# The last stage of a hybrid decoder kernel: float32 products replaced by three float32r passes each

## What was changed

From the fifth w_out product on (`WHOLE = 4`), every weight unit is split on the chip. ScalarE copies it into a float32r tile (`wh`, six places), and VectorE, for every fourth unit GpSimd, subtracts that from the unit into a second float32r tile (`wl`). The moving rows are split likewise (`bh`/`bl` the branches, `mh`/`ml` the merged rows, `hh`/`hl` the normed rows, `vh`/`vl` the rows of the down projection). Each block product becomes three float32r matmuls, high by high, high by remainder and remainder by high. A unit's buffer is free for the next transfer when its split is done. The merged rows and V shrink to rings of 2 and 4 tiles.

```diff
+    WHOLE, PLACES, AHEAD, VROWS = 4, 6, 4, 4
+    SPLIT0 = unit_first[WHOLE]
...
-        gated, merged = sb("t_gated", [P, 2, 2, N]), sb("t_merged", [P, KD, N])
-        hn, yn, y = sb("t_hn", [P, KD, N]), sb("t_yn", [P, KD, ND]), sb("t_y", [P, KD, ND])
+        gated, merged = sb("t_gated", [P, 2, 2, N]), sb("t_merged", [P, 2, N])
+        yn, y = sb("t_yn", [P, KD, ND]), sb("t_y", [P, KD, ND])
...
-        U, Y, V = sb("t_U", [P, 2, UW]), sb("t_Y", [P, 2, N]), sb("t_V", [P, FT, ND])
+        U, Y, V = sb("t_U", [P, 2, UW]), sb("t_Y", [P, 2, N]), sb("t_V", [P, VROWS, ND])
         nps = ps[:, BANKS:BANKS + 2, :]
+        wh, wl = ([sb(f"t_{n}{i}", [P, KD, P], F32R) for i in range(PLACES)] for n in ("wh", "wl"))
+        bh, bl = (sb(f"t_{n}", [P, NY, N], F32R) for n in ("bh", "bl"))
+        mh, ml, hh, hl = (sb(f"t_{n}", [P, KD, N], F32R) for n in ("mh", "ml", "hh", "hl"))
+        vh, vl = (t[:, :, :].rearrange("p k n -> p (k n)")[:, 0:FT * ND].rearrange("p (k n) -> p k n", n=ND) for t in (bh, bl))
...
+        def split_done(eng, s):
+
+            if of_pool(s):
+                eng.wait_ge(w_lo_pool, (s - SPLIT0 + 1) // 4)
+            else:
+                eng.wait_ge(w_lo, s - SPLIT0 + 1 - (s - SPLIT0 + 1) // 4)
+
+        def remainder(eng, s):
+
+            at, n = (s - SPLIT0) % PLACES, units[s][3]
+            eng.wait_ge(w_hi, s - SPLIT0 + 1)
+            return eng.tensor_tensor(wl[at][:, 0:n, :], w[s % RAW][:, 0:n, :], wh[at][:, 0:n, :].bitcast(F32), ALU.subtract)
...
             def load(s):
-                if s >= RAW:
+                if s >= RAW and s - RAW < SPLIT0:
                     sp.wait_ge(used, s - RAW + 1)
+                elif s >= RAW:
+                    split_done(sp, s - RAW)
...
+            def three_products(out, s, ks, hi, lo, begins, ends):
+
+                at = (s - SPLIT0) % PLACES
+                for k in ks:
+                    for a, (l, r) in enumerate(((wh, hi), (wh, lo), (wl, hi))):
+                        ins = pe.matmul(out, l[at][:, k, :], r[:, k, :], start=begins and k == 0 and a == 0, stop=ends and k == ks[-1] and a == 2)
+                return ins
...
             for i in range(2, NPROD):
                 bank_free(pe, i)
                 if i == WO:
-                    pe.wait_ge(merged_done, KD)
+                    pe.wait_ge(m_lo, KD)
                 for s in range(unit_first[i], unit_first[i + 1]):
                     _, _, k, n, _, begins, ends = units[s]
+                    if i < WHOLE:
+                        pe.wait_ge(w_in[s % RAW], 16 * (s // RAW + 1))
+                        full_product(pe, place(i), w[s % RAW], branches[:, k:k + n, :], begins, ends).then_inc(used, 1)
+                        continue
+                    split_done(pe, s)
                     if i < WO:
-                        rows = branches[:, k:k + n, :]
+                        pe.wait_ge(b_lo, k // KD + 1)
+                        hi, lo = bh[:, k:k + n, :], bl[:, k:k + n, :]
                     elif i < UP:
-                        rows = merged
+                        hi, lo = mh, ml
                     elif i < DOWN:
-                        rows = hn
+                        hi, lo = hh, hl
                     else:
-                        pe.wait_ge(v_done, k + n)
-                        rows = V[:, k:k + n, :]
-
-                    pe.wait_ge(w_in[s % RAW], 16 * (s // RAW + 1))
+                        pe.wait_ge(v_lo, k + n)
+                        hi, lo = vh[:, k:k + n, :], vl[:, k:k + n, :]
                     if i == UP:
-                        pe.wait_ge(weighted, KD - 1)
-                        full_product(pe, place(i), w[s % RAW][:, 0:KD - 1, :], rows[:, 0:KD - 1, :], True, False)
-                        pe.wait_ge(weighted, KD)
-                        full_product(pe, place(i), w[s % RAW][:, KD - 1:KD, :], rows[:, KD - 1:KD, :], False, True).then_inc(used, 1)
+                        pe.wait_ge(h_lo, KD - 1)
+                        three_products(place(i), s, range(KD - 1), hi, lo, True, False)
+                        pe.wait_ge(h_lo, KD)
+                        three_products(place(i), s, range(KD - 1, KD), hi, lo, False, True).then_inc(used, 1)
                     else:
-                        full_product(pe, place(i), w[s % RAW], rows, begins, ends).then_inc(used, 1)
+                        three_products(place(i), s, range(n), hi, lo, begins, ends).then_inc(used, 1)
                 if WO < i <= UP:
                     add_squares(i - WO - 1)
...
+            def high(s):
+
+                at, n = (s - SPLIT0) % PLACES, units[s][3]
+                act.wait_ge(w_in[s % RAW], 16 * (s // RAW + 1))
+                if s - SPLIT0 >= PLACES:
+                    act.wait_ge(used, s - PLACES + 1)
+                act.activation(wh[at][:, 0:n, :], w[s % RAW][:, 0:n, :], ACT.Copy).then_inc(w_hi, 1)
+
+            def high_rows(p):
+
+                act.wait_ge(v_done, p + 1)
+                if p == 0:
+                    act.wait_ge(used, unit_first[WO])
+                act.activation(vh[:, p, :], V[:, p % VROWS, :], ACT.Copy).then_inc(v_hi, 1)
+
             act.preload_act_table_set("natural_log_exp_and_others")
-            for i in range(NPROD):
+            at = SPLIT0
+            for part in range(NY // KD):
+                act.activation(bh[:, part * KD:(part + 1) * KD, :], branches[:, part * KD:(part + 1) * KD, :], ACT.Copy).then_inc(b_hi, 1)
+                for _ in range((1, 3, 0)[part]):
+                    high(at)
+                    at += 1
+            for i in range(2, NPROD):
+                while at < split_until(i, AHEAD):
+                    high(at)
+                    at += 1
...
+                if WO <= i < UP:
+                    m = i - WO
+                    act.wait_ge(evacuated, evacuated_before(i))
+                    if m == 0:
+                        act.wait_ge(norms_in, 32)
+                    act.activation(hh[:, m, :], x[:, m, :], ACT.Copy, scale=nw[:, m:m + 1]).then_inc(h_hi, 1)
...
                         stage(p)
+                        if p:
...
-                    dve.tensor_tensor(merged[:, m, :], gated[:, m % 2, 0, :], gated[:, m % 2, 1, :], ALU.add).then_inc(merged_done, 1)
+                    if m >= 2:
+                        dve.wait_ge(m_lo, m - 1)
+                    dve.tensor_tensor(merged[:, m % 2, :], gated[:, m % 2, 0, :], gated[:, m % 2, 1, :], ALU.add).then_inc(merged_done, 1)
+                    if i >= 2:
+                        dve.wait_ge(merged_done, m + 1)
+                        dve.wait_ge(m_hi, m + 1)
+                        dve.tensor_tensor(ml[:, m, :], merged[:, m % 2, :], mh[:, m, :].bitcast(F32), ALU.subtract).then_inc(m_lo, 1)
...
+                if p >= VROWS:
+                    dve.wait_ge(v_lo, p - VROWS + 1)
+                dve.tensor_tensor(V[:, p % VROWS, 0:OWN], Y[:, s, 0:OWN], ps[:, bank_of(i), HALO:NQ], ALU.mult)
+                dve.tensor_tensor(V[:, p % VROWS, OWN:ND], Y[:, s, NQ:N], ps[:, bank_of(i), NQ:N], ALU.mult).then_inc(v_done, 1)
+
+            def low_of_branches(part):
+
+                dve.wait_ge(b_hi, part + 1)
+                rows = slice(part * KD, (part + 1) * KD)
+                dve.tensor_tensor(bl[:, rows, :], branches[:, rows, :], bh[:, rows, :].bitcast(F32), ALU.subtract).then_inc(b_lo, 1)
...
+            at = SPLIT0
             for i in range(NPROD):
+                if i == 2:
+                    for part in range(NY // KD):
+                        low_of_branches(part)
+                        for _ in range((1, 2, 0)[part]):
+                            remainder(dve, at).then_inc(w_lo, 1)
+                            at += 1
+                while i >= 2 and at < split_until(i, AHEAD - 1):
+                    if not of_pool(at):
+                        remainder(dve, at).then_inc(w_lo, 1)
+                    at += 1
...
-                    dve.tensor_scalar(hn[:, m, :], x[:, m, :], nw[:, m:m + 1], None, ALU.mult).then_inc(weighted, 1)
+                    dve.wait_ge(h_hi, m + 1)
+                    dve.scalar_tensor_tensor(out=hl[:, m, :], in0=x[:, m, :], scalar=nw[:, m:m + 1], in1=hh[:, m, :].bitcast(F32),
+                                             op0=ALU.mult, op1=ALU.subtract).then_inc(h_lo, 1)
...
+            def remainders_before(i, at):
+
+                while at < split_until(i, AHEAD - 1):
+                    if of_pool(at):
+                        remainder(pool, at).then_inc(w_lo_pool, 1)
+                    at += 1
+                return at
+
+            def low_rows(p):
+
+                pool.wait_ge(v_hi, p + 1)
+                if p == 0:
+                    pool.wait_ge(used, unit_first[WO])
+                pool.tensor_tensor(vl[:, p, :], V[:, p % VROWS, :], vh[:, p, :].bitcast(F32), ALU.subtract).then_inc(v_lo, 1)
```

(47 more changed lines are left out.)

## What the kernel has to compute

```python
y_ssm = y_ssm.reshape(bsz, L, D_INNER).astype(x.dtype) @ w_ssm_out   # 2048 x 1024
y_gdn = rmsnorm(y_gdn, gdn_norm_w) * jax.nn.silu(gate.reshape(bsz, L, GDN_HEADS, GDN_DV).astype(f32))
y_gdn = y_gdn.reshape(bsz, L, GDN_HEADS * GDN_DV).astype(x.dtype) @ w_gdn_out   # 1024 x 1024
merged = jax.nn.sigmoid(mg_ssm) * y_ssm + jax.nn.sigmoid(mg_gdn) * y_gdn
x = x + merged @ w_o                                                  # 1024 x 1024
...
h = rmsnorm(x, norm_w)
gt, up = split_cols(h @ w_up, (D_FF, D_FF))                           # 1024 x 5632
gt, new_conv = causal_dwconv(gt, s_conv, conv_w)
return x + (jax.nn.silu(gt + conv_b) * up) @ w_down, new_conv         # 2816 x 1024
...
y = rmsnorm(x, norm_f_w)
```

## Where the time went without the edit

| | |
|---|---|
| time, median of 3 runs (lowest to highest) | 1112.33 us (1109.65 to 1154.87) |
| the profiled execution, its own time | 1109.81 us |
| its span (slowest core) | 1108.0 us |
| spans of the other cores | 1087.8 to 1104.7 us |
| TensorE matmul busy | 1022.1 us (92%) |
| VectorE / ScalarE / GpSimd busy | 653.4 / 448.3 / 356.4 us |
| last stage, first transfer issued to the end | 897.66 to 1108.0 us |

### Its profile

The page is one execution under the profiler, slowest core; times in us unless marked ns, Lnnn a source line. Parts: engine busy times, 40 slices in busy tenths (PEclk is TensorE's granted clock), DMA queues, the critical chain, the costliest instruction groups (busy, mean ns, idle before and its releaser), DMA issues. The chain is left out here.

```text
span 1108.0 us, 21548 instructions; the slowest of 8 cores (1087.8 to 1108.0 us)
## 1 busy us (share of the span) xinstructions
PE 1022.1 (92%) x8025; PEld 966.4 (87%) x8025; DVE 653.4 (59%) x1398; ACT 448.3 (40%) x972; POOL 356.4 (32%) x617
## 2 busy tenths in 40 slices
PE   3998999999999999978975999996999989999997
PEld 2998999999999999977954888885786889999997
DVE  3897766777666888547253677664878521233411
ACT  4554445455465555256523433434372310211110
POOL 0133454444445556022048656304332200001000
PEclk8998999999999999899998899997989898888889
DMA  7002534343433422779764445225000669878760
GB/s 229 15 30 78 166 113 152 96 139 115 155 123 125 133 78 97 234 234 335 250 148 98 127 113 123 61 50 147 2 20 19 202 231 324 307 238 246 219 201 20
DMA packets 116048, 160.49 MB, mean 145 GB/s; under 512 B 40050, under 2 KB 79602, under 8 KB 114794
## 3 DMA queue, kind: packets, MB, share of 16 engines
q1 hardware_dynamic: 115946, 159.12, 47.4%
HBM read 131.64 MB, written 27.45 MB: 144 GB/s over the span
## 5 line engine op out<-in xcount | busy, mean ns | idle before, releaser
L569 PE MATMUL c_ps<-h_hi,pwh 128*128 128x262 f32 (+1 forms) x952 | 273.3, 287 | 3.6 <-DVE pwl L873 2.9
L569 PE MATMUL c_ps<-h_lo,pwh 128*128 128x262 f32 (+1 forms) x952 | 271.2, 285 | 0.0
L569 PE MATMUL c_ps<-h_hi,pwl 128*128 128x262 f32 (+1 forms) x952 | 270.9, 285 | 0.0
L569 PEld LDWEIGHTS c_ps<-h_hi,pwh 128*128 128x128 f32 x952 | 180.8, 190 | 4.4 <-DVE pwl L873 4.1
L569 PEld LDWEIGHTS c_ps<-h_lo,pwh 128*128 128x128 f32 x952 | 181.2, 190 | 0.0
L569 PEld LDWEIGHTS c_ps<-h_hi,pwl 128*128 128x128 f32 x952 | 180.9, 190 | 0.0
L908 DVE SCALAR_TENSOR_TENSOR p_flat<-p_flat,p_cw 128x1047 f32<-128x1047 f32 x102 | 136.1, 1335 | 0.1
L873 DVE TENSOR_TENSOR pwl<-pw,pwh 128x512 fp32r<-128x512 f32 x68 | 66.8, 983 | 47.3 <-ACT pwh L698 47.1
L1074 POOL COPY p_new<-p_flat 128x3 f32<-128x3 f32 x34 | 42.2, 1241 | 78.4 <-DVE p_flat L898 78.4
L1041 POOL TENSOR_TENSOR ptemp<-pw 128x512 f32<-128x512 f32 x17 | 24.5, 1444 | 130.4 <-DMA pw<-in_w_in 123.6
L710 ACT ACTIVATE p_flat<-c_ps 128x262 f32<-128x262 f32 x96 | 35.7, 386 | 73.9 <-PE c_ps L569 73.8
(11 more groups left out here) (504 smaller groups left out, 2307.2 us busy)
## 6 DMA issues: line engine op xcount, KB each, us to landing
projected<-c_O SPq DMA_DIRECT2D x36, 522.0 KB, 4.9
pw<-in_w_in SPq DMA_DIRECT2D x72, 256.0 KB, 4.0
c_first_w<-in_w_own SPq DMA_DIRECT2D x21, 512.0 KB, 6.7
o_w<-in_w_own SPq DMA_DIRECT2D x21, 512.0 KB, 11.7
f_kv<-projected SPq DMA_DIRECT2D x5, 1024.0 KB, 6.6
c_xb<-projected SPq DMA_DIRECT2D x17, 256.0 KB, 3.5
t_w<-in_w_up SPq DMA_DIRECT2D x8, 512.0 KB, 5.1
o_kl<-projected SPq DMA_DIRECT2D x2, 1792.0 KB
```

What stands on the lines that cost most here:

```text
L569: ins = pe.matmul(out, l[s % RING][:, k, :], r[b][:, j, k, :], start=(begins and k == 0 and a == 0), stop=(k == HK - 1 and a == 2), skip_g ...
```

## On the chip

Slower: a run takes 27.3% more time than it did.

The kernel with the change took 1413.0 us (median of 4 runs, 1412.38 to 1414.68) against 1112.16 us before: a ratio of 1.273, 95% interval 1.270 to 1.276. It is 300.8 us slower, far outside the range of 1148 to 1212 us.

What follows compares the result with a forecast made beforehand. TensorE was taken to bound the last stage: 2208 passes at full clock, 254 us for the old 197 us (+57 us), plus some 8 us of idle TensorE, gave 1177 us, range 1148 to 1212 us.

Steps and rivals of the forecast that it cites:

- TensorE bounds the stage: Last stage: TensorE is busy all the time in both windows, so the change is worth its effect on TensorE's pace.
- a narrow pass is set by its weight load and not by its columns: Last stage's float32r passes: loading 128 weight columns, about 106 ns, sets the pace; streaming 134 columns would take 56 ns.
- a load, and so a pass, takes 106 to 122 ns at full clock, likeliest 115: Last stage: each of 2208 float32r passes takes 106 to 122 ns, likeliest 115 ns, estimated from recorded weight loads.
- the thinner stream "should be granted" full clock: Last stage: passes streaming fewer columns should run at full clock, so 2208 passes take 254 us, +57 us.
- 254 us of passes: Last stage: 2208 float32r passes at full clock in place of a 197 us stretch, +57 us.
- the longer chains add some 8 us of idle time: Between stages: a copy and a subtraction more for branches, merged, normed and down rows add some 8 us of idle TensorE.
- the splits, at about 2 us a unit, fit beside 24 passes of 115 ns: Last stage: weight splits, 0.98 us per 512 columns or about 2 us a unit, fit beside 24 passes of 115 ns.
- The strongest way to the other side: Last stage: loads hide behind streams, 60 ns a pass, kernel about 1068 us; chance 0.09 of over 2% faster.
- the old stretch of 197 us: Kernel before, fifth w_out product to the end: 1472 float32 records for 736 block products, about 905 to 1102 us.

## Review

### Why the prediction was wrong

The direction was right, the size far off: 1177 us were forecast with 1148 to 1212 us as the range, and 1413.0 us were measured. The main cause of the measured outcome is TensorE's clock: the split passes ran at half clock for the whole stage, 212 ns each where they take 111 ns at full clock. 2208 passes x 0.101 us = 223 us of the 301 us lost. With the first 720 passes streaming their columns twice, which brought the clock back, and the other 1488 passes as in the change, the kernel took 1191 us, where the change itself took 1405 us on another chip. The paces give this difference: 1488 x 0.101 + 720 x 0.086 = 212 us.

- That TensorE bounds the stage: right. It is busy in 50 of 50 us in w_up from 1100 us on, and in 40 of 40 us in w_down.
- That a narrow pass is set by its weight load and not by its columns: right. Passes of 64 instead of 134 columns left the kernel at 1405.8 us; halving the loaded columns brought the pass to about 60 ns and the kernel to 1131.7 us.
- That a load, and so a pass, takes 106 to 122 ns at full clock, likeliest 115: right, 111 ns measured. The estimate came from loads of 64 and 128 columns recorded with 137 and 190 ns. The Trainium skill ("TensorE: Matmul & The Clock Gate", "LDWEIGHTS (loading the stationary operand)") gives columns / 1.2 in ns for a load; for 128 columns that is an estimate of 107 ns. The 111 ns agree with it within 4%, while the 212 ns of the change are about twice that, at half the clock.
- That the thinner stream "should be granted" full clock: this is the step that failed. It was argued from the passes alone, and nothing in the rows showed narrow passes coming out of an idle wait. The clock fell to 0.50 in the 7 to 8 us in which TensorE waited for the first split, and passes of 134 columns never brought it back, although TensorE was busy for 480 of the 490 us; passes of 268 columns did so in 4.5 us, and one float32 product of 134 columns a block, behind the same wait, within 5 us. 254 us of passes became 2208 x 0.212 = 468 us, 214 us more than forecast.
- That the longer chains add some 8 us of idle time: too small, and judged by the wrong measure. 8.0 us went ahead of the stage and 490 - 480 = 10 us inside it, against 1.3 us of idle time in the stretch of the kernel before. But the price of the first 8 us was not 8 us; it was the clock of the next 490 us. With that wait filled by float32 matmuls of no use the passes ran at 111 ns for 48 us (133 ns on the die whose clock was 0.81), until a wait of 1.52 us ahead of w_o took the clock again; the kernel took 1366 us.
- That the splits, at about 2 us a unit, fit beside 24 passes of 115 ns: right, with the price too high and yet little room. A remainder of a whole unit took VectorE 1.22 us where nothing slowed it. At 111 ns a pass VectorE was busy for 42 of 50 us, with much else than splits, and TensorE still for 50 of 50. With one float32 product a block in place of three passes the same splits cost 62 us (1141 against 1079 us).
- The strongest way to the other side, passes of 60 ns: not met. Only halved weight loads gave about 60 ns, and then the splits bounded the stage.

The sum as it should have been: the old stretch of 197 us goes; 468 us of passes, about 18 us of idle time and some 7 us of the 32 norm records come (an estimate, 32 x 224 ns, twice their 112 ns at full clock), 296 us more; 301 us were measured.

Even with the clock held, the change loses, for 3 x 111 = 333 ns stand against 2 x 112 = 224 ns of a float32 block product at full clock, or 2 x 135 = 270 ns at 0.81. The kernel of 1191 us, at full clock in nearly the whole stage, was still 112 us behind the kernel before.

### What to carry to other kernels

Splitting float32 into three float32r passes loses where the load of the weights outweighs the streamed columns: at 262 columns a pass costs 123 ns, at 134 still 111 ns, while a float32 record costs 112 ns at 134 columns and 430 ns at 512 (from 700.48 to 701.34 us the kernel before has two of them). From these I estimate 2 x 220 = 440 ns for a float32 product of 262 columns, against 3 x 123 = 369 ns for the passes; no run here compares the two at that width. Price a matmul as the larger of load and stream, in clocks, and then ask separately at which clock it will run: a wait of TensorE ahead of a long run of narrow passes can cost far more than the wait, here 8 us of waiting and then some 220 us of half clock. So look at the granted clock in the first windows after every wait that a change adds. Where narrow passes must follow a wait, put work ahead of them that is known from a trace to bring the clock back; here passes of 268 columns and float32 products did. Filling one wait is not enough if a later one follows: it gave back only some 39 us.

### What the runs showed of the hardware that was not expected

The granted clock depended on what came before: the same narrow passes ran at 1.00 for some 165 us (1488 x 111 ns) when they began at 1.00, and at 0.50 for 490 us when they began at 0.50, with TensorE busy in 100% and in 98% of the time. Wide passes (268 columns) brought it back after about 4.5 us, and passes of 134 columns whose loads were halved after 4 us. Float32 products of 134 columns did so within 5 us, and a mix with one wide pass of three did not on 30 of 32 cores (4 executions of 8). Between narrow passes it was lost within about 4 us of a wait of 1.52 us, on all eight cores; between wide passes the same wait left it at 1.00.

Busy time therefore hides the clock: the kernels before and after both show TensorE busy in 92 to 93% of the span, at a mean clock of 0.93 and 0.78.

VectorE was slowed beside GpSimd. VectorE's multiply of 134 columns, 299 ns in the kernel before, took 1339 ns in the mean of 22 after the change. In the kernel with one float32 product (start us, duration us) it took 2.46 us beside a remainder of GpSimd and 0.28 us without one:

```profile
1043.30 2.91 POOL L3088 TENSOR_TENSOR t_wl<-t_w,t_wh 128x1024 fp32r<-128x1024 f32 x1 [1.40 <-ACT t_wh L3217]
...
1043.91 2.46 DVE L3321 TENSOR_TENSOR t_Y<-t_Y,t_shifted 128x134 f32<-128x134 f32 x1
```

```profile
1049.58 0.28 DVE L3321 TENSOR_TENSOR t_Y<-t_Y,t_shifted 128x134 f32<-128x134 f32 x1
```

The multiply ends 0.2 us after GpSimd's subtraction does. That the two wait for a shared way to memory is argued from this, not tested; in the change it costs nothing, since TensorE bounds the stage.
